# Two first weight tiles in one 512-column stream, paired score matmuls, one convolution chunk on VectorE

## The diff under test

In the eight sections that begin with `first_ups`, one matmul now reads 256 columns of each of the two neighbouring ring slots, 512 in all, and both slots are released at the end. Of the differential attention's eight maps the first six have their scores computed two at a time: the two maps lie on different groups of 32 rows and go to different PSUM banks. Every transposed probability set is now copied by ScalarE, not every other one by VectorE; the sub-norm's squares move to ScalarE, and its gain is applied after the transpose instead of before. In the conformer, convolution chunk 3 leaves TensorE and becomes 31 multiply-adds on VectorE, in parts of ten between weight tiles; gate 3 goes ahead of a tile's preparation, the table of the SiLU function is loaded earlier, and two of three filler matmuls ahead of the normalised rows are gone.

```diff
@@ -44,6 +44,7 @@
 Z_LEN, TAP_SETS = 284, 8
 Z_ACT = ((0, 0), (1, 0), (2, 1), (3, 1), (0, 2), (1, 3))
 AHEAD = 3
+VEC_CHUNK = 3
 TW = 2048
 STEPS = FF // 256
 
...
@@ -379,6 +380,10 @@
 
             return z_odd if j % 2 else z_even
 
+        def conv_at(c, h=0):
+
+            return c + 1 - (c > VEC_CHUNK) if c < 6 else c + 2 * h
+
         def two(v):
             return v.rearrange("p (a b) -> p a b", a=2)
 
@@ -420,6 +425,14 @@
         def mask_of(m):
             return masks[:, 1 if m < B_END else 0, :]
 
+        def side_by_side(m):
+
+            return m < C_MAPS - 2
+
+        def score_bank(m):
+
+            return 0 if side_by_side(m) and m % 2 else 5
+
         def ends_set(m):
 
             return m is not None and (m >= C_MAPS or m % 2 == 1)
...
@@ -639,20 +652,27 @@
 
             def first_ups(prev, sec):
 
+                a, b = tile_ready(sec, 0), tile_ready(sec, 1)
+
+                def part(t, kc, w0, w1, off, stop):
+                    n, cols = 256 * (w1 - w0), slice(kc * 256, (kc + 1) * 256)
+                    return three(ps[:, t, off:off + n].rearrange("p (j n) -> p j n", n=256), xT_h[:, kc, t * P:(t + 1) * P], xT_l[:, kc, t * P:(t + 1) * P],
+                                 w_hi[:, w0:w1, cols], w_lo[:, w0:w1, cols], kc == 0, stop)
+
                 for t in range(NT):
-                    for j in range(2):
-                        tile_ready(sec, j)
-                        for kc in range(KC):
-                            if t == 0 and j == 1 and kc == 4 and not slow_feed(prev, sec):
-                                feed_x(prev, sec, 1)
-                            ins = wide_part(sec, j, t, kc, 256, slice(kc * 256, (kc + 1) * 256), t, 256 * j,
-                                            kc == 0, kc == KC - 1)
-                        if t == 1:
-                            ins.then_inc(used[sec.slot(j)], 1)
-                        if j == 1 and t == 0:
-                            ins.then_inc(wu_ready.sem, 1)
-                    if t == 0 and slow_feed(prev, sec):
-                        feed_x(prev, sec, 1)
+                    for kc in range(KC):
+                        pe.wait_ge(xT_lo.sem, xT_lo.at(sec, 8 * t + kc + 1))
+                        if t == 0 and kc == 6 and not slow_feed(prev, sec):
+                            feed_x(prev, sec, 1)
+                        if t == 1 and kc == KC - 1:
+                            part(t, kc, a, a + 1, 0, False).then_inc(used[a], 1)
+                            part(t, kc, b, b + 1, 256, True).then_inc(used[b], 1)
+                        else:
+                            ins = part(t, kc, a, b + 1, 0, kc == KC - 1)
+                    if t == 0:
+                        ins.then_inc(wu_ready.sem, 1)
+                        if slow_feed(prev, sec):
+                            feed_x(prev, sec, 1)
 
             def turn_ups(sec, t, src, ready):
 
@@ -846,11 +866,23 @@
                     pe.matmul(ps[:, 5, P:P + S], qkT[r, b % 2, P:S], qkT[r, b % 2, S:2 * S], start=True,
                               stop=True).then_inc(scores_ready.sem, 1)
 
+                def scores_pair(m):
+
+                    b = block_of(m)
+                    pe.wait_ge(qkT_sb.sem, qkT_sb.at(sec, b + 1))
+                    pe.wait_ge(max_ready.sem, max_ready.at(sec, m))
+                    if m == 0:
+                        pe.wait_ge(kv_half.sem, kv_half.at(sec, 2))
+                    for i in (m, m + 1):
+                        r = rows_of(i)
+                        pe.matmul(ps[:, score_bank(i), 0:P], qkT[r, b % 2, 0:P], qkT[r, b % 2, S:S + P], start=True, stop=True)
+                    for i in (m, m + 1):
+                        r = rows_of(i)
+                        pe.matmul(ps[:, score_bank(i), P:P + S], qkT[r, b % 2, P:S], qkT[r, b % 2, S:2 * S], start=True,
+                                  stop=True).then_inc(scores_ready.sem, 1)
+
                 def pT_copied(e):
-                    if e % 2:
-                        pe.wait_ge(pT_a.sem, pT_a.at(sec, e // 2 + 1))
-                    else:
-                        pe.wait_ge(pT_v.sem, pT_v.at(sec, e // 2 + 1))
+                    pe.wait_ge(pT_sb.sem, pT_sb.at(sec, e + 1))
 
                 def turn_probs(m):
                     e = set_of(m)
@@ -970,7 +1002,10 @@
                     if s == TURN_C:
                         turn_c()
                     m = map_at(s - 1)
-                    if m is not None:
+                    if m is not None and side_by_side(m):
+                        if m % 2 == 0:
+                            scores_pair(m)
+                    elif m is not None:
                         scores(m)
                     m = map_at(s - 3)
                     if ends_set(m):
@@ -1109,8 +1144,8 @@
                     bank = c % 4 - tok.start // 64
                     if c == 0:
                         pe.wait_ge(taps_ready, 1)
-                    if c >= 4:
-                        pe.wait_ge(conv_a.sem, conv_a.at(sec, c - 3 + tok.start // 64))
+                    if c >= 4 and c - 4 + tok.start // 64 != VEC_CHUNK:
+                        pe.wait_ge(conv_a.sem, conv_a.at(sec, conv_at(c - 4 + tok.start // 64)))
                     pe.wait_ge(z_act.sem, z_act.at(sec, c // 2 + 1))
                     pe.wait_ge(z_vec.sem, z_vec.at(sec, c // 2 + 1))
                     for r in range(TAP_SETS):
@@ -1135,14 +1170,14 @@
                 up(sec, 4, 4)
                 up(sec, 5, 5)
                 conv(2)
-                conv(3)
                 pe.wait_ge(glu_done.sem, glu_done.at(sec, 2))
                 up(sec, 6, 6)
                 up(sec, 7, 7)
                 conv(4)
                 conv(5)
                 pe.wait_ge(glu_done.sem, glu_done.at(sec, 4))
-                pe.wait_ge(conv_a.sem, conv_a.at(sec, 4))
+                pe.wait_ge(conv_a.sem, conv_a.at(sec, conv_at(2)))
+                pe.wait_ge(conv_v.sem, conv_v.at(sec, 1))
                 for t in range(NT):
                     for c in range(4):
                         ins = back(c, t)
@@ -1150,10 +1185,10 @@
                 conv(6, slice(0, P))
                 conv(7, slice(0, P))
                 conv(6, slice(P, S))
-                pe.wait_ge(conv_a.sem, conv_a.at(sec, 8))
+                pe.wait_ge(conv_a.sem, conv_a.at(sec, conv_at(7)))
                 back_late(0)
                 conv(7, slice(P, S))
-                pe.wait_ge(conv_a.sem, conv_a.at(sec, 10))
+                pe.wait_ge(conv_a.sem, conv_a.at(sec, conv_at(7, 1)))
                 back_late(1)
 
                 def turn_half(t, k):
@@ -1181,7 +1216,7 @@
                     elif k < 3:
                         ins.then_inc(out_first.sem, 1)
 
-                keep_busy(0, 3)
+                keep_busy(0, 1)
                 pe.wait_ge(y_normed.sem, y_normed.at(sec, 1))
                 for k in range(4):
                     turn_half(0, k)
@@ -1445,14 +1480,15 @@
                         block_out(m)
                     if s == TURN_C:
                         act.wait_ge(feed_T.sem, feed_T.at(sec, 1))
-                        act.activation(u_h[:, 0, :, :].rearrange("p a b -> p (a b)"), ps[:, 4, :], ACT.Copy).then_inc(feed_hi.sem, 1)
+                        act.activation(u_h[:, 0, :, :].rearrange("p a b -> p (a b)"), ps[:, 4, :], ACT.Copy,
+                                       scale=gain("subg", sec.layer, 0)).then_inc(feed_hi.sem, 1)
                     m = map_at(s - 3)
-                    if ends_set(m) and set_of(m) % 2:
+                    if ends_set(m):
                         e = set_of(m)
                         act.wait_ge(pT_ready.sem, pT_ready.at(sec, e + 1))
                         if e >= 3:
                             act.wait_ge(pv_ready.sem, pv_ready.at(sec, pv_of(e - 3) + 1))
-                        act.activation(pT[:, e % 3, :], ps[:, 6, 0:384], ACT.Copy).then_inc(pT_a.sem, 1)
+                        act.activation(pT[:, e % 3, :], ps[:, 6, 0:384], ACT.Copy).then_inc(pT_sb.sem, 1)
                     m = map_at(s - 1)
                     if m is not None:
                         act.wait_ge(max_ready.sem, max_ready.at(sec, m + 1))
@@ -1469,6 +1505,9 @@
                         if i == CH + 5:
                             act.wait_ge(used[sec.slot(OUT_TILE)], sec.fill(OUT_TILE) + 1)
                         act.activation(pair_out(i)[0], ps[:, 7, 0:S], ACT.Copy).then_inc(feed_hi.sem, 1)
+                    if s == 12:
+                        act.wait_ge(pv_sb.sem, pv_sb.at(sec, CH))
+                        act.activation(tmp[:, 0:512], mixed.rearrange("p t n -> p (t n)"), ACT.Square).then_inc(sub_sq.sem, 1)
                     if s == 8:
                         evac(sec, 3)
                     if s == 11:
...
@@ -1569,22 +1608,25 @@
                         ins = act.activation(csg[:, j % 2, f, :], ps[:, 4 + (2 * j + 1) % 4, f * S:(f + 1) * S], ACT.Sigmoid,
                                              bias=gain("bpw1", 1, c))
```

(92 more changed lines are left out.)

## The program it belongs to

```python
D_MODEL, SEQ, D_FF, CF_KERNEL = 1024, 256, 4096, 31
...
def causal_attn(q, k, v, scale, coef):       # differential heads: 4 heads x 2 maps, 32 features each
    ...
        sc = jnp.einsum('bhmqd,bhmkd->bhmqk', qblk, k).astype(jnp.float32) * scale
        sc = jnp.where(kpos[None, :] <= qpos[:, None], sc, NEG)
        p = jnp.einsum('bhmqk,m->bhqk', jax.nn.softmax(sc, axis=-1), coef)
        return jnp.einsum('bhqk,bhkd->bhqd', p.astype(v.dtype), v)
...
def mixer_diff(qc, kc, vc, lam_params, subln_g, lam_init, cos32, sin32):
    ...
    out = causal_attn(q, k, v, C_QK ** -0.5, coef)
    out = rmsnorm(out, subln_g, C_SUBLN_EPS) * (1.0 - lam_init)
    return from_heads(out)
...
def conformer_conv_mixer(x, w_pw1, b_pw1, w_dw, b_dw, ln_g, ln_b, w_pw2, b_pw2):
    h = x @ w_pw1 + b_pw1
    a, gate = jnp.split(h, 2, axis=-1)
    h = a * jax.nn.sigmoid(gate)
    h = causal_depthwise_conv(h, w_dw) + b_dw        # 31 taps, one filter per feature
    ...                                              # LayerNorm over the 1024 features
    h = jax.nn.silu(hf).astype(x.dtype)
    return h @ w_pw2 + b_pw2
...
def squared_relu_mlp(x, w1, w2):
    return jnp.square(jax.nn.relu(x @ w1)) @ w2
```

## The kernel as it stood

| what | value |
|---|---|
| time, median of 3 runs | 1966.97 us (1966.68 to 1967.55) |
| the profiled execution's own time | 1967.56 us |
| its span in the profile | 1965.7 us |
| TensorE busy | 1939.8 us (99%) |
| TensorE weight loads | 1639.8 us (83%) |
| VectorE busy | 1286.5 us (65%) |
| ScalarE busy | 974.8 us (50%) |
| GpSimd busy | 71.2 us (4%) |
| memory traffic | 172 GB/s over the span |
| granted TensorE clock | 0.999 of full speed |
| chain that ended last | TensorE 90%, VectorE 5%, ScalarE 1% |

### Its profile

The page is one execution under the profiler, slowest core; times in us unless marked ns, Lnnn a source line. Parts: engine busy times, 40 slices in busy tenths (PEclk is TensorE's granted clock), DMA queues, the critical chain, the costliest instruction groups (busy, mean ns, idle before and its releaser), DMA issues.

```text
span 1965.7 us, 26500 instructions
## 1 busy us (share of the span) xinstructions
PE 1939.8 (99%) x10853; PEld 1639.8 (83%) x10853; DVE 1286.5 (65%) x1673; ACT 974.8 (50%) x1270; POOL 71.2 (4%) x108
## 2 busy tenths in 40 slices
PE   8999999999999999999999999999999999999998
PEld 7878888878887887888888888889888888788887
DVE  6967666876565675586666576656766568457664
ACT  6545444655444444454456654454544454445443
POOL 0100000100000000001000000000000000000000
PEclk9999999999999999999999999999999999999999
DMA  7426554435653753466544266545565555445551
GB/s 255 140 96 214 189 192 133 169 100 190 191 192 131 246 191 128 152 220 191 191 141 153 87 215 193 193 139 190 187 214 193 193 189 190 161 153 187 190 189 63
DMA packets 196417, 340.65 MB, mean 173 GB/s; under 512 B 5757, under 2 KB 127241, under 8 KB 196296
## 3 DMA queue, kind: packets, MB, share of 16 engines
q1 hardware_dynamic: 194408, 332.06, 51.3%
q10 hardware_dynamic: 1888, 6.89, 1.0%
HBM read 337.88 MB, written 1.05 MB: 172 GB/s over the span
## 4 chain that ended last, share of the span: by engine, by line
PE 90%; DVE 5%; ACT 1%; issue 1%; POOL 0%; DVEq 0%; ACTq 0%
PE ps L573 20%; PE ps L575 20%; PE ps L574 20%; PE ps L704 14%; PE ps L702 8%; PE ps L701 2%; PE ps L1118 1%; PE ps L595 1%; PE ps L1064 1%; PE ps L846 1%; DVE arena L2046 1%; PE ps L845 1%; DVE x_res L1835 0%; PE ps L861 0%; PE ps L1079 0%
## 5 line engine op out<-in xcount | busy, mean ns | idle before, releaser
L1773 DVE TENSOR_TENSOR w_lo<-w_raw,w_hi 128x2048 fp32r<-128x2048 f32 x299 | 689.9, 2312 | 267.1 <-ACT w_hi L1250 266.5
L1250 ACT ACTIVATE w_hi<-w_raw 128x2048 fp32r<-128x2048 f32 x301 | 574.1, 1912 | 103.0 <-PE ps L575 86.4
L704 PE MATMUL ps<-xT,w_hi 128*128 128x512 f32 x1176 | 419.5, 396 | 0.0
L573 PE MATMUL ps<-w_hi,u_h 128*128 128x512 f32 (+1 forms) x1032 | 404.3, 392 | 2.9 <-DVE u_l L2201 1.1
L575 PE MATMUL ps<-w_hi,u_l 128*128 128x512 f32 (+1 forms) x1032 | 399.3, 387 | 0.0
L574 PE MATMUL ps<-w_lo,u_h 128*128 128x512 f32 (+1 forms) x1032 | 399.2, 387 | 0.0
L702 PE MATMUL ps<-xT,w_lo 128*128 128x256 f32 x1344 | 347.4, 279 | 0.0
L573 PE MATMUL ps<-w_hi,xT 128*128 128x512 f32 (+2 forms) x832 | 295.1, 355 | 4.3 <-DVE xT L1847 3.1
L574 PE MATMUL ps<-w_lo,xT 128*128 128x512 f32 (+2 forms) x832 | 289.0, 347 | 0.0
L575 PE MATMUL ps<-w_hi,xT 128*128 128x512 f32 (+2 forms) x832 | 288.9, 347 | 0.0
L702 PEld LDWEIGHTS ps<-xT,w_lo 128*128 128x128 f32 x1344 | 253.4, 189 | 13.6
(11 more groups left out here) (241 smaller groups left out, 1839.7 us busy)
## 6 DMA issues: line engine op xcount, KB each, us to landing
w_raw<-mlp_w_dram SPq DMA_DIRECT2D x128, 1024.0 KB, 5.3
w_raw<-ret_w_in_dram SPq DMA_DIRECT2D x48, 1024.0 KB, 5.1
w_raw<-w_up_dram SPq DMA_DIRECT2D x32, 1024.0 KB, 5.4
w_raw<-w_down_dram SPq DMA_DIRECT2D x32, 1024.0 KB, 4.9
w_raw<-w_in_dram SPq DMA_DIRECT2D x16, 1024.0 KB, 5.3
w_raw<-ret_w_out_dram SPq DMA_DIRECT2D x16, 1024.0 KB, 4.9
w_raw<-cf_w_pw_dram SPq DMA_DIRECT2D x12, 1024.0 KB, 5.3
w_raw<-sc_w_in_dram SPq DMA_DIRECT2D x12, 1024.0 KB, 5.1
```

The lines of the kernel that those rows point to most:

```text
L573: pe.matmul(dst, lh, rh, start=start, stop=False)
L704: ins = pe.matmul(ps[:, bank, :], w_hi[:, slot, wsl], both, start=False, stop=kc == KC - 1)
L1250: act.activation(w_hi[:, slot, :], w_raw[:, slot, :], ACT.Copy).then_inc(hi_ready[slot], 1)
L1773: tt(w_lo[:, slot, :], w_raw[:, slot, :], w_hi[:, slot, :].bitcast(F32), ALU.subtract).then_inc(lo_ready[slot], 1)
```

## Timing with the edit

The edit saved 0.62% of the run time.

The changed kernel takes 1954.92 us (median of 4 runs, 1954.67 to 1955.57) against 1966.91 us before (median of 4): 12.0 us less, a ratio of 0.9938 with a 95% interval of 0.9925 to 0.995.

The account below looks back on a forecast made before the run. TensorE was taken to bound the kernel, busy 99% of the span, until VectorE or ScalarE answers too late. Savings of 5 us (wide stream), 3 us (scores) and 1.5 us (conformer) sum to 9.5 us: 1957.5 us, range 1951.5 to 1963.5.

Parts of the forecast that it names:

- the wide stream: First two up tiles: one 512-column matmul (0.227 us) replaces two of 256 (0.240 us); 384 x 0.013 = 5 us saved.
- The scores, forecast 3 us: Attention: six pairs of maps save at most 6 x 0.85 = 5 us if fully side by side; 3 us counted.
- The forecast that no new wait would come: First two up tiles: the next half's tokens enter at nearly the same moment as before, so no new wait there.
- ScalarE, feared as the new limit: Attention, strongest way to slower: 16 moved probability copies at 0.56 us add 9 us and hide the scores' gain; no chance given.
- The conformer, forecast 1.5 us: Conformer: one convolution chunk off TensorE, most of its gain lost to a gate wait; with the shorter filler, 1.5 us.
- a late gate: Conformer: ten taps (4.4 us) ahead of the second gate may make TensorE wait some 2.8 us for it.
- the shorter filler: Conformer: counted within the 1.5 us gain, with no size of its own.
- The chunk's price: Conformer convolution: two chunks took about 5.3 us of TensorE, so removing one gives 2.6 us back.
- The taps: Conformer, VectorE: 31 steps of about 0.44 us, the per-chunk time of its gating operation, 13.6 us in all.

## Review

### Why the prediction was right on the time, and where its steps missed

The forecast was 1957.5 us (range 1951.5 to 1963.5), by 9.5 us of work taken from TensorE; the kernel came to 1954.92 us, 12.0 us faster and inside the range. The main cause is the one it named: TensorE is busy for 99% of the span before and after, and each part of the change shortens its stream (1939.8 us busy before, 1924.3 after) or a wait of it. In the traces the eight sections that begin with the two up tiles gave 3.9 us by them, the two attention sections 3.6 us from their first score on, the conformer's convolution 3.45 us and its end 1.4 us. With 0.6 us of the program's start, which varied as much among executions with the same start, that is all of the 12.9 us by which the profiled spans differ. No single part makes the result; undone one at a time the two tiles cost 3.9 us in the trace, the paired scores 2.7, the chunk 4.0 and the early table 1.3. That the forecast came so near is in part luck: the wide stream was counted too high and the conformer far too low.

**The wide stream, forecast 5 us, measured 3.9 us.** The price per pair was right: 0.226 us for 512 columns against two times 0.120. The count was not: the last feature chunk of the second half stays in two halves of 256 columns, so 45 pairs per section are merged and not 48, which makes 0.58 us, and five of the six MLPs gained 0.55 to 0.61. The sixth, behind the conformer, gained 0.40: there TensorE waited 0.23 us for the second half's tokens before and 0.45 after. In the conformer and the short convolution only 0.3 us each arrived: the second half's tokens are transposed there after the whole first half, and TensorE's waits for tokens in the two sections grew from 0.8 to 1.3 us in the trace (before, then after):

```profile
PE ps L595 <- DVE arena L1860: 0.8, 4, 0.2
```

```profile
PE ps L608 <- DVE arena L1901: 1.3, 4, 0.5
```

The forecast that no new wait would come held for five MLPs but not for these three sections. With the tiles streamed one after the other again, the kernel took 1959.73 us, 4.1 of the 12.0 us given up.

**The scores, forecast 3 us, measured 2.2 to 2.7 us.** The pair runs fully side by side: 0.85 us for two maps where one took 0.85 us, so 2.55 us leave each section's stream. On matmuls on different row groups of the array, the Trainium skill, "TensorE: Matmul & The Clock Gate", in the part on packing small matmuls, says that they run concurrently; this trace agrees, 0.85 us for both. But VectorE still masks one map after the other, and TensorE's waits in the section rose by about 1.5 us, 1.0 of it for VectorE's maxima, so about half was given back. The size came out right by a cautious guess; no wait was priced. With single scores the second attention section was 1.35 us longer, and the pairs alone made it 1.11 us shorter.

**What the sum left out in attention.** Both attention sections together became 3.6 us shorter, counted from their first score. The moves of copies, squares and gain from VectorE to ScalarE had been taken as a risk only; by difference they gained about 0.5 to 0.7 us per section (1.81 in all, less 1.35 or 1.11 for the pairs), among it the 0.4 us wait for the sub-norm's result, which is gone. ScalarE, feared as the new limit, cost TensorE one wait of 0.5 us for a query and key copy per section, which the pairs alone bring as well; 9 us had been feared.

**The conformer, forecast 1.5 us: the step that failed, and the largest miss.** It gave 4.8 us by chunk and end. The forecast's own terms do not make 1.5: 2.6 us for the chunk less 2.8 for a late gate is -0.2, and the shorter filler had no price. Three things went wrong in it.
- The chunk's price was read from a row that began inside the work: 96 instructions in 5.3 us. The row was cut by the start of the stretch shown. In the trace of the kernel before, the whole group is:

```profile
1037.93 7.11 PE L1118 MATMUL ps<-z_even,arena 128*32 128x256 f32 x128
1044.97 0.39 PE L573 MATMUL ps<-xT,w_hi 128*128 128x256 f32 x1
```

Two chunks are 128 instructions and 7.04 us to the next matmul, so one is worth 3.5 us and not 2.6.
- The late gate does not delay TensorE. The prediction charged 2.8 us for a wait of TensorE for a gate that it called the second; the row it read, at 1057.66 us before, is of the third. The program makes the last pair of up tiles wait for a count of two, that is for the second gate, which was over at 1036.5 us, while those tiles started at 1054.17. The third gate is needed for chunk 4, for which VectorE's copies ended at 1059.9 and which TensorE reached at 1065.88: six us to spare. The taps were even dearer than thought, 31 in 15.9 us against 13.6, and cost TensorE nothing all the same. The margin did shrink at the fourth gate: its copies on VectorE ended at 1073.29 and TensorE took up chunk 6 at 1073.94, 0.65 us later, where before it had been 1.57. With chunk 3 put back on TensorE the conformer was 4.04 us longer, 3.45 us of it the chunk.
- The end was worth 1.4 us, not a fraction. The prediction looked at the fillers, but the table load ahead of the normalisation was on the path, as the trace of the kernel before has it:

```profile
1091.87 1.28 ACT L1612 ACT_TABLE_LOAD   x1
...
1093.28 1.19 ACT L1592 ACTIVATE arena<-ps,gshift,grs 128x1024 f32<-128x1024 f32 x1
...
1094.52 1.09 PE L1161 MATMUL ps<-ident,arena 128*128 128x128 f32 x8 [0.65 <-ACT arena L1592]
```

These are 1.28 us of ScalarE's time between the last convolution copy and the rows that TensorE waits for. With the table late and the fillers back the conformer was 1.34 us longer. On the price of such a load the Trainium skill, "ScalarE: Activation LUTs", section "What ACT_TABLE_LOAD costs", states about 1283 ns and a drain of about 1380 ns with it. The trace agrees on the first, 1.28 us, but the gain of 1.34 us has no room for a second part of that length on this path: with the table late the rows began 0.12 us behind the end of the load.

By the medians the forecast was 2.5 us too careful. By the profiled spans it was 3.4 us: the wide stream gave 1.1 us less than counted, the attention sections 0.6 us and the conformer 3.3 us more, and 0.6 us came with the program's start.

**What stays open.** The times of one kernel spread by up to 5 us (with the paired scores alone, 1965.1 to 1970.05 us), so the smaller shares above rest on traces, one for each kernel. The traces themselves agree well where nothing was changed: with paired scores and the moves to ScalarE the first attention section took 79.50 to 79.52 us from its first score to its end in three of four; in the fourth it took 81.10 us, with the granted clock at 0.50 for 3.1 us of them. The moves to ScalarE were not undone by themselves, nor was the third or fourth gate's new place. The pause in the convolution's last half chunk with chunk 3 back on TensorE was not explained.

### What to carry to other kernels

Where one engine is full for the whole span, price each part of a change by the distance between starts in its stream, count instructions by the code and not by one merged row, and take off the waits that the shorter stream uncovers: of the 2.55 us that the paired scores saved per section about 1.0 went to waits for VectorE, which still worked map by map, and 0.5 to a copy of ScalarE. Before a delayed step is charged, look up which count the waiting engine waits for, and when it needs it. An activation table that can be loaded in idle time should not stand between a copy and the step that the full engine waits for.

### What was not expected of the hardware

Two float32 score maps of 32 features, on different row groups and in different banks, cost no more than one: 0.85 us. A chain of taps on VectorE took 0.52 us a step (5.16 us for ten), against 0.44 us for the gate's step of the same 128x256 size, which reads PSUM and depends on no step before it. The section with the program's start varied by up to 2.1 us between executions with the same code in it: 0.6 us of it ahead of the first score, most of the rest in 3.1 us in which the granted clock was 0.50. Over the whole span: of the ten executions with the paired scores alone, the three at a mean granted clock of 0.999 took 1965.1 to 1966.1 us, the one at 0.996 took 1970.05 us.
